# Three edits in the order of work of a one-core streaming encoder step: when two gate rows are loaded, where one gate panel is selected, how one attention head is grouped

### What is the reference?

```python
def modulate(x, c, norm_g, w_mod, b_mod):
    mod = jax.nn.silu(c) @ w_mod + b_mod
    shift, scale, gate = jnp.split(mod, 3, axis=-1)
    h = rms_norm(x, norm_g) * (1 + scale[:, None, :]) + shift[:, None, :]
    return h, gate[:, None, :]
...
        if l % 2 == 0:
            y, S, va = even_mixer(h, ...)   # gMLP heads beside 8 retention heads, y = concat(ya, yb) @ w_out
        else:
            y, S = odd_mixer(h, ...)        # 8 heads of gated linear attention (GLA), y = y @ w_out
        x = x + gate * y
    return rms_norm(x, final_g), ...
```

### Which lines change?

There are three edits. First, the last retention panel's gate rows are loaded by the same loop that loads the first panel's, in the last retention head, into another place (offset 0 of the work area); the last GLA panel's rows and the final norm's weights are issued right behind the first GLA panel's rows, ahead of POOL's additions to `x`. Second, the selection of the last gate panel (`select`) runs behind the first granule of the first retention head's projection, and TensorE's wait for it is put in front of that head's scores. Third, in the first GLA head the lower blocks run behind granule 5 as before, while the transposes `key_tails` run behind granule 6 and the last level of the scores behind granule 7, where both ran behind granule 7.

```diff
--- before.py
+++ after.py
@@ -212,7 +212,7 @@
         fin_g = carve(2580, D)
         out_tmp = {"gm": carve(5120, NT, W), "rt": carve(3216, NT, W), "gl": carve(276, NT, W)}
         out_g = {"gm": carve(6656, 2, W), "rt": carve(5776, 2, W), "last rt": carve(4752, 2, W), "gl": carve(7444, 2, W)}
-        edge_g = {"rt": carve(7312, 2, W), "gl": carve(5140, 2, W)}
+        edge_g = {"rt": carve(0, 2, W), "gl": carve(5140, 2, W)}
 
 
         names = """passed hi_ready lo_ready w_used acc_full const_in ws_in bs_in x_in c_in ident_done
@@ -615,17 +615,16 @@
                 apart(pool)
                 if not (kind == "rt" and before and not behind):
                     gate_rows(out_g["last rt" if kind == "rt" and not behind else kind], pn, s["g_in"])
+                if kind == "gl" and before:
+                    pool.wait_ge(s["up_done"], 2 * (N_RT + CH_GL * C_HEADS))
+                    pool.wait_ge(s["pst_out"], 16 * (B_HEADS + C_HEADS))
+                    gate_rows(edge_g[kind], 3, s["edge_in"])
+                    pool.dma_start(fin_g, a["final_g"].partition_broadcast(P)).then_inc(s["fg_in"], 16)
                 for t in range(NT):
 
                     pool.wait_ge(acc_out[t], ai + 1 + LEAD)
                     xs = x[:, t, bass.ds(pn * W, W)]
                     pool.tensor_tensor(xs, xs, out_tmp[kind][:, t, :], ALU.add).then_inc(s["x_added"], 1)
-                if kind != "gm" and before and not behind:
-                    pool.wait_ge(s["up_done"], 2 * N_RT if kind == "rt" else 2 * (N_RT + CH_GL * C_HEADS))
-                    pool.wait_ge(s["pst_out"], 16 * (B_HEADS if kind == "rt" else B_HEADS + C_HEADS))
-                    gate_rows(edge_g[kind], 3, s["edge_in"])
-                    if kind == "gl":
-                        pool.dma_start(fin_g, a["final_g"].partition_broadcast(P)).then_inc(s["fg_in"], 16)
 
             def ret_setup():
                 pool.wait_ge(s["x_added"], NT * O_RT + LEAD)
@@ -692,10 +691,10 @@
                     .then_inc(s["pst_out"], 16)
                 rsqrt(h + (2 + A_HEADS))
                 if isinstance(h, int) and h == B_HEADS - 1:
-                    g = out_g["last rt"]
-                    pool.dma_start(g[:, 0, :], gate_dram[0, 0, 0:W].partition_broadcast(P)).then_inc(s["g_in"], 16)
-                    pool.dma_start(g[:, 1, :], gate_dram[0, 1:NC9, 0:W]
-                                   .rearrange("b (o n) -> b o n", o=1).to_broadcast([NB, LS, W])).then_inc(s["g_in"], 16)
+                    for g, c0, landed in ((out_g["last rt"], 0, s["g_in"]), (edge_g["rt"], 3 * W, s["edge_in"])):
+                        pool.dma_start(g[:, 0, :], gate_dram[0, 0, c0:c0 + W].partition_broadcast(P)).then_inc(landed, 16)
+                        pool.dma_start(g[:, 1, :], gate_dram[0, 1:NC9, c0:c0 + W]
+                                       .rearrange("b (o n) -> b o n", o=1).to_broadcast([NB, LS, W])).then_inc(landed, 16)
                 for c in range(2):
                     st_store(ret_piece, ret_s[0], h, c, h * CH_RT + c, 4)
                 if not (isinstance(h, int) and h == B_HEADS - 1):
@@ -1943,8 +1942,7 @@
                             turned(before)
 
             def ret_setup():
-                select(N_MOD - 1, SC)
-                pe.wait_ge(s["sel_done"], N_MOD)
+                pass
 
             def ret_prompt(before):
 
@@ -2001,7 +1999,7 @@
                 if before:
                     project(r, ai, {0: lambda: ret_prompt(before), 1: first_round, 3: lambda: ret_round(before, 2)})
                 else:
-                    project(r, ai)
+                    project(r, ai, {0: lambda: select(N_MOD - 1, SC)})
                 if mid:
                     turn_out(before, 0)
                     mid()
@@ -2029,6 +2027,7 @@
                 def scores():
 
                     pe.wait_ge(s["qkT_done"], h * NT + NT)
+                    pe.wait_ge(s["sel_done"], N_MOD)
                     at_least(pe, s["sT_done"], h + LEAD)
                     for k0, q0, n, c0 in ((0, 0, 256, 0), (128, 128, 128, 256), (256, 256, 128, 384)):
                         for kt in range(KH):
@@ -2156,8 +2155,11 @@
                     key_tails()
                     level(2).then_inc(s["sc_full"], 1)
 
-                late = 1 if first else 0
-                project(r + 2, ai + 1, {0: first_turns, 1: lambda: turn(2), 4 + late: lower_blocks, 6 + late: last_blocks})
+                if first:
+                    project(r + 2, ai + 1, {0: first_turns, 1: lambda: turn(2), 5: lower_blocks, 6: key_tails,
+                                            7: lambda: level(2).then_inc(s["sc_full"], 1)})
+                else:
+                    project(r + 2, ai + 1, {0: first_turns, 1: lambda: turn(2), 4: lower_blocks, 6: last_blocks})
 
                 def prompt():
                     for t in range(NT):
```

### What did one profiled run look like?

How to read it: one execution, slowest core, us unless ns; L and a number is a source line. 1 busy time by engine, 2 the same in 40 slices (tenths; PEclk the granted TensorE clock), 3 DMA queues, 4 the chain that set the end, 5 groups by cost and what they waited for, 6 DMA issues and landing times.

```text
span 2758.5 us, 36724 instructions
## 1 busy us (share of the span) xinstructions
PE 2693.2 (98%) x13329; PEld 2065.9 (75%) x13329; DVE 1277.8 (46%) x1864; ACT 888.1 (32%) x1255; POOL 520.7 (19%) x622
## 2 busy tenths in 40 slices
PE   6999999999999999999999999999999999999997
PEld 3667777777788888888877777787868777787866
DVE  2334343333345445355545463544644464544555
ACT  1423222222223332323323534422434334422431
POOL 2201130002211013111123120231122121231113
PEclk7999999999999999999999999999999999999999
DMA  9867676657644456455554364555456364655464
GB/s 376 315 245 246 215 244 221 231 204 237 220 151 152 157 179 198 131 175 176 167 160 131 94 216 150 200 160 184 157 181 195 118 230 144 201 150 186 158 201 135
DMA packets 297093, 523.44 MB, mean 190 GB/s; under 512 B 26649, under 2 KB 125097, under 8 KB 296425
## 3 DMA queue, kind: packets, MB, share of 16 engines
q1 hardware_dynamic: 256882, 389.17, 42.8%
q0 software_dynamic: 40064, 132.31, 14.1%
HBM read 460.40 MB, written 60.96 MB: 189 GB/s over the span
## 4 chain that ended last, share of the span: by engine, by line
PE 89%; issue 3%; DMA 2%; DVE 2%; POOL 2%; ACT 1%; DVEq 0%; SPq 0%; POOLq 0%; ACTq 0%
PE acc L1703 75%; PE turn L1703 5%; PE scores L1703 4%; PE mixed L1703 4%; DMA state<-in_w_mod 1%; POOL work L572 1%; DMA work<-in_w_mod 1%; DMA work<-gate_rows 1%; PE turn L1851 1%; DVE state L1655 1%; PE turn L2015 0%; PE turn L2105 0%; POOL small L536 0%; POOL out L667 0%; DVE work L1646 0%
## 5 line engine op out<-in xcount | busy, mean ns | idle before, releaser
L1703 PE MATMUL acc<-whi,hT_hi 128*128 128x512 f32 x2496 | 992.4, 398 | 8.0 <-ACT work L1049 3.2
L1703 PE MATMUL acc<-whi,hT_lo 128*128 128x512 f32 x2496 | 973.8, 390 | 0.0
L1703 PE MATMUL acc<-wlo,hT_hi 128*128 128x512 f32 x2496 | 973.6, 390 | 0.0
L1127 DVE TENSOR_TENSOR wlo<-raw,whi 128x1024 fp32r<-128x1024 f32 x413 | 523.1, 1276 | 590.6 <-ACT whi L780 589.6
L780 ACT ACTIVATE whi<-raw 128x1024 fp32r<-128x1024 f32 x413 | 434.8, 1059 | 896.4 <-PE acc L1703 896.3
L1703 PEld LDWEIGHTS acc<-whi,hT_hi 128*128 128x128 f32 x2496 | 469.2, 188 | 158.0 <-issue 53.6
L1703 PEld LDWEIGHTS acc<-whi,hT_lo 128*128 128x128 f32 x2496 | 469.3, 188 | 100.8
L1703 PEld LDWEIGHTS acc<-wlo,hT_hi 128*128 128x128 f32 x2496 | 469.8, 188 | 92.3
L1703 PE MATMUL acc<-whi,yT_hi 128*128 128x512 f32 x768 | 303.1, 395 | 11.6 <-DVE work L1371 8.2
L1138 DVE TENSOR_TENSOR wlo<-raw,whi 128x1024 fp32r<-128x1024 f32 x131 | 165.5, 1265 | 302.3 <-ACT whi L794 301.4
L1703 PE MATMUL acc<-wlo,yT_hi 128*128 128x512 f32 x768 | 300.2, 391 | 0.0
(11 more groups left out here) (239 smaller groups left out, 1818.3 us busy)
## 6 DMA issues: line engine op xcount, KB each, us to landing
raw<-in_w_in_o SPq DMA_DIRECT2D x384, 256.0 KB, 3.2
state<-in_w_mod SPq DMA_DIRECT2D x154, 512.0 KB, 5.8
raw<-in_w_in_e SPq DMA_DIRECT2D x256, 256.0 KB, 3.1
raw<-in_w_in_e SPq DMA_DIRECT2D x96, 512.0 KB, 6.6
out<-state POOLq DMA_DIRECT2D x96, 512.0 KB, 3.9
state<-in_state_gla POOLq DMA_DIRECT2D x64, 512.0 KB, 5.9
raw<-in_w_out_o SPq DMA_DIRECT2D x128, 256.0 KB, 3.6
raw<-in_w_out_e SPq DMA_DIRECT2D x32, 512.0 KB, 6.9
```

The source lines that it names most:

```text
L1127: dve.tensor_tensor(wlo[jj][:, :, :], raw[jj][:, :, :], whi[jj][:, :, :].bitcast(F32), ALU.subtract).then_inc(s["lo_ready"], 1)
L1703: return pe.matmul(out, lhsT, rhs, start=start, stop=stop, skip_group_check=True)
```

### What were the times without the change?

| what | value |
|---|---|
| median of 3 runs | 2761.28 us (2758.18 to 2761.85) |
| the profiled execution | 2760.06 us, span 2758.5 us |
| TensorE busy | 2693.2 us, 98% of the span |
| DVE, ACT, POOL busy | 1277.8 us, 888.1 us, 520.7 us |
| chain that ended last, on TensorE | 89% |
| DMA, mean over the span | 190 GB/s |

### Did it help?

New time over old: 0.996, so close to no change.

The changed kernel takes 2749.82 us (median of 8 runs, 2748.27 to 2752.98), the kernel before, timed beside it, 2760.76 us. The ratio is 0.996 with a 95% interval of 0.9952 to 0.9969: faster by 10.9 us, inside the range given, where a gain of 15.0 us was forecast. One of the eight runs of the kernel before took 4891.39 us; without it its median is 2760.23 us and the gain 10.4 us. The profiled execution took 2749.11 us.

What follows compares the result with a forecast made beforehand. TensorE, busy for 98% of the span, was taken to bound the kernel. Terms 1.5 + 2.85 + 3.33 + 3.22 + 5.4 = 16.3 us, less 1.3 us held back, gave 2746.3 us, range 2742.5 to 2752.5 us.

Steps and rivals of the forecast that it cites:

- retention's second panel: TensorE's 4.90 us wait for DVE's gate product at retention's second output panel: 2.85 us counted as going, about 2 us left.
- 1.3 us held back: Allowance taken off the summed 16.3 us for landings later than hoped.
- strongest way to the other side: Transfers moved forward delay GLA's first panel and retention's second rows stay late: 2758 us; no chance of its own given.
- late rows in retention: Retention's second output panel: its gate rows still land late, so that place pays nothing.
- late rows in GLA: GLA's first output panel: transfers moved forward delay its rows and weights, a new wait of some 3 us.
- Selection: Last gate panel's selection between two phases: TensorE's waits of 0.72 and 0.77 us are covered behind a granule, 1.5 us.
- First GLA head: TensorE's 3.22 us wait for ScalarE's accumulator copies, queued behind key-tail copies, goes, with a 1.87 us slow restart.
- GLA's second panel: GLA's second output panel: rows land well before needed, so TensorE's whole 3.33 us wait for DVE's gate product goes.
- The restart: TensorE restarts slowly behind each of three long waits: 1.87 us at the first GLA head, about 5.4 us for three.

### Why was the prediction right in its range and wrong in one term?

**The main cause.** TensorE sets the end, and the change took away four of its waits: one for ScalarE in the first GLA head (3.22 us), one for gate rows at GLA's second output panel (3.33 us), and two short ones around a selection (0.72 and 0.77 us). Behind each of the two long ones TensorE also restarted slowly, its first matmuls running at half clock. With these restarts the places gave 5.1, 5.2 and 1.4 us between the two traces, 11.7 us in all; less 1.0 us lost at retention's second panel, and with 0.4 us by which the second trace led before any edit, that is the 11.0 us between the spans, and 10.9 us between the medians. With the key tails of the first GLA head put back alone the kernel took 2754.69 us, a gain of 7.1 us against the kernel before timed beside it (2761.78 us) in place of 10.9 us; with GLA's rows put back alone it took 2754.38 us, a gain of 5.5 us (against 2759.89 us). The intervals of these two ratios (from 0.9963 and from 0.9966) overlap slightly with that of the changed kernel (to 0.9969), so the losses of 3.8 and 5.4 us are rough; that the waits come back, 3.22 us and, at GLA's panel, 2.79 us, is seen in the traces. The selection was not undone alone; its 1.4 us are read from the two traces.

The forecast was a gain of 15.0 us: 16.3 us added up, less 1.3 us held back. Three of its four places came out as forecast, and the fourth, retention's second panel with 4.65 us (2.85 us of wait and 1.8 us of restart), gave nothing in the changed kernel's trace. The other three alone come to 11.7 us. The time stayed inside the range because the range left room for one such term. The prediction had named late rows in retention as half of the strongest way to the other side; the other half, late rows in GLA, did not come in that trace.

**Selection, 1.5 us forecast.** Right: the selection of the last gate panel now stands behind a granule of the first retention head; TensorE goes on with the next granule, and nothing waits for the selection any more. The traces differ by 1.4 us there.

**First GLA head, 3.22 us and a restart of 1.87 us forecast.** Right: ScalarE copies the key tails from 1566.96 us, under the last granule, and the next granule's 18 matmuls take 4.11 us where they took 5.95 us after the wait.

**GLA's second panel, 3.33 us and a restart of some 1.8 us forecast.** Right: in the changed kernel's trace the transfers moved ahead delayed neither the first panel's rows nor the weights enough for TensorE to see it, and from 2678.55 us 204 matmuls run in 46.37 us, 0.227 us each. It is not always so: in a kernel with the same GLA part (the one with retention's second rows issued behind the last state store) the first panel's rows took 7.77 us to land, VectorE waited 1.55 us for them and TensorE 0.64 us.

**Retention's second panel, 2.85 us and a restart of 1.8 us forecast.** This step failed. The prediction took it that the panel's gate rows land late because the last panel's rows are ahead of them, so that with those moved away TensorE's wait of 4.90 us falls to about 2 us and the slow restart goes. The wait was 4.99 us in the changed kernel's trace, and 3.70 and 3.77 us in two more kernels with the same retention part (with the first GLA head's key tails put back, and with GLA's rows put back); TensorE restarted slowly in all three. The prediction counted what the rows in front cost, and held all else fixed. But the first link of the panel's chain is GpSimd's wait until the last state store has landed; behind it come the additions to `x` (3.8 us), VectorE's statistics (1.9 us) and its splits of weights (3.5 us). The two row transfers, moved ahead, run ahead of that store, and pushed it back. In five kernels with these rows issued ahead of the store, the changed one among them, GpSimd issued the store after 1.20 us of idle time; it landed after 5.71, 5.71 and 5.78 us in three of them and 6.58 us in one with more rows issued behind it, and in the fifth nothing waited for it there. In three kernels without the rows ahead it came after 0.56 or 0.57 us and landed in 4.52 to 4.61 us. With the last panel's rows not loaded at all TensorE's wait was 1.88 us, close to the 2 us that the prediction meant to leave, though a slow restart stayed, and the kernel took 2745.04 us, a gain of 14.9 us against the kernel before beside it. So the size of the wait was right for rows that vanish, and wrong for rows that move. With the rows put back where they were before the change, and the other edits kept, the wait was 4.98 us and the kernel took 2752.03 us, not told apart from the changed one by time. With GpSimd's wait for the stores moved behind the output panels TensorE's wait went altogether, and the kernel took 2743.44 us, a gain of 18.3 us.

**The restart.** The prediction priced the slow stretch behind a long wait as one figure, 1.8 to 1.9 us. That held at the two GLA places, and in retention it was too low for the changed kernel. In its trace TensorE idles 4.99 us up to 1441.06 us, the clock falls while it idles, and it then runs at half clock until about 1446 us (stretch, us, busy PE, PEld, DVE, ACT, POOL, granted clock, DMA share, GB/s):

```profile
1438.00:1440.00 2.00, 0.00 (x0) 0.00 (x0) 1.12 (x1) 0.00 (x0) 0.00 (x0) 0.87 0.88 270
1440.00:1442.00 2.00, 0.94 (x2) 0.83 (x3) 1.69 (x3) 0.00 (x0) 0.82 (x1) 0.50 0.92 304
1442.00:1444.00 2.00, 2.00 (x6) 1.54 (x5) 1.55 (x2) 0.00 (x0) 2.00 (x2) 0.50 0.71 266
1444.00:1446.00 2.00, 2.00 (x6) 1.52 (x6) 0.00 (x0) 0.00 (x0) 2.00 (x3) 0.50 0.53 114
1446.00:1448.00 2.00, 2.00 (x10) 1.61 (x9) 1.72 (x3) 0.08 (x1) 1.06 (x2) 0.92 0.67 230
1448.00:1450.00 2.00, 2.00 (x11) 1.65 (x10) 1.14 (x2) 0.98 (x1) 0.00 (x0) 1.00 0.53 174
```

A granted clock of 0.50 is 1.2 GHz of 2.4. The 120 matmuls behind this wait took 29.96 us, those behind the wait of 4.90 us in the kernel before 28.98 us: the 1.0 us lost in retention. In six traces with waits of 1.88 to 4.99 us there, these 120 took 28.87 to 30.12 us; without a wait they would take 27.4 us, an estimate from the 192 matmuls that ran in 43.77 us where the wait was gone. The Trainium skill, page "TensorE: Matmul & The Clock Gate", section "What's actually happening", names these two levels and puts the lower one behind idling. This trace agrees: whole stretches stand at 0.50 or 1.00, 0.87 and 0.92 hold the changes between them, and the fall comes in a stretch in which TensorE does nothing.

The landing on which all of this hangs is that of transfers from GpSimd. The Trainium skill, page "DMA: Bandwidth & Descriptors", section "Anatomy of one DMA — SWDGE (gpsimd) path", puts most of such a transfer's fixed cost into its completion and not its setup. No run here splits a landing into the two. What the traces show is that an issue of a state store takes GpSimd 0.75 us and that the landing follows 4.5 to 6.6 us behind its start, moving of the data included.

### What carries over to other kernels?

Before taking a transfer out of the way of another, follow the waiting instruction back past the transfer: if an earlier link (here the landing of a store that the additions behind it did not need) ends only a little sooner, the transfer is worth that difference alone. A transfer moved ahead is not free where it goes; look at what is issued behind it on the same engine and who waits for it. Price a wait of TensorE together with the half clock behind it, but as a range, since at the same place 120 matmuls took 29.96 us behind a wait of 4.99 us and 28.98 us behind one of 4.90 us.

### What was not expected of the hardware?

GpSimd's issue of a store sometimes idles 1.20 us where its neighbours idle 0.5 to 0.6 us, and at the same place in each execution: in the kernel before it is the last store of an earlier head (1.19 us, at 1269.20 us), in the other kernels too, and with two more transfers ahead it is also the last head's last store, 22 issues further on. That last store also landed later, in 5.71 us against 4.61 us. A count of issues alone is not shown to bring the pause: in the kernel before, the 22nd issue behind the store at 1269.20 us is a row transfer at 1434.10 us, with no idle time in front of it. The mechanism stays open.

A wait of 2.79 us at GLA's second panel was followed by full clock in one execution (granted 1.00 throughout, first matmul 0.50 us), waits of 3.22 and 3.33 us in the kernel before by half clock (granted 0.50 from 1576 to 1578 us and 0.55 from 2714 to 2716 us, first matmuls 0.73 and 0.80 us). Behind a wait of 1.88 us in retention the first matmul also took 0.50 us, but the granted clock fell to 0.50 at 1439 us, about 1 us after TensorE had resumed at 1437.94 us, and the 120 matmuls took 29.11 us. So a short wait does not always spare the engine the slow stretch.
